# A new order for the comparisons, merges and transpositions behind the expert choices, and buffers of their own width for the narrow comparisons

## The edit

Three things are done together. `FIRST_ORDER` takes the tiles for `ga` and `gm` as 0 to 5, then 8 to 31, and last 6 and 7, in place of 0 to 31. The first six comparisons, which are one to six tiles wide, get buffers of their own (`seen`), so that only later ones (`ahead`, four in turn) wait for a merge. The comparisons of the tiles 14 to 19 go from ScalarE to VectorE, which then has 8, 9 and 14 to 31. And `PLAN` puts the words in another order: the flags `uf` of tiles 8 and 9 come after four more comparisons in place of six, nine merges come together behind the third set's `line`, and the last `spread` stands behind two `tr` and two `gm` with no `ga` between, where it stood behind three `tr`, two `ga`, one `pd` and four `gm`.

```diff
--- before.py
+++ after.py
@@ -90,15 +90,15 @@
 kv*2 q_rope gate kv cx fold kv q_rope glu*2 kr kr_fold kv_T glu*2 q_rope_T q_abs kv_T q_abs fold kr_T q_abs
 proj_s*2 q_abs proj_s*2 scores proj_s*2 probs_T*2 out_lat*2 proj_s out_lat*2 value*4 fold proj_a*2 proj_s proj_a*2
 own proj_a gains proj_a*11 gains mix_T out*16 norm h_T h_rep  peer*4 gains*2 peer*2 keys exp peer*3 spread peer
-keys line ga*2 exp ga*2 peer*3 spread gm*4 ga*6 gm*2 uf peer keys line gm*2 ga*2 exp gm*2 ga*2 uf peer*2 spread
-gm*2 uf ga*2 gm*2 keys line ga*2 exp uf gm*2 tr ga tr pd ga tr gm*2 spread line pd fo uf gm*2 uf dot ga*2 uf tr pd
-fo dot ga*2 uf gm*2 tr pd fo dot ga*2 uf gm*2 tr pd fo dot ga*2 uf gm*2 tr pd fo dot ga*2 uf gm*2 tr pd fo dot ga*2
-uf gm*2 pd fo dot gm*2 fo dot gelu dot same weigh dot same mg dot flag take dot flag same mg turned dot flag dot
-flag put same mg dot same mg dot gelu same mg dot flag weigh same mg dot flag same mg dot flag mg take same dot
-flag turned same mg vrow dot put same mg vrow dot same flag mg vrow dot same mg vrow dot gelu same flag mg vrow*2
-take weigh same mg turned vrow put same flag mg vrow*2 same mg take vrow same flag mg turned vrow put same mg vrow
-same flag mg vrow same mg take vrow same flag mg turned vrow put same mg vrow same flag mg flag mg take turned put
-vrow*16 norm
+keys line ga*2 exp ga*2 peer*3 spread ga*4 uf peer keys line ga exp gm*9 ga*2 uf peer*2 ga spread gm ga*2 uf*2 keys
+line gm*2 exp tr gm*2 tr spread line pd gm*2 ga*2 uf ga*2 uf dot tr pd fo gm*2 ga*2 uf dot tr pd fo gm*2 ga*2 uf
+dot tr pd fo gm*2 ga*2 uf dot tr pd fo gm*2 ga*2 uf dot tr pd fo gm*2 ga*2 uf dot tr pd fo gm*2 ga*2 uf dot pd fo
+gm*2 ga*2 fo gm*2 dot gelu dot same weigh dot same mg dot flag take dot flag same mg turned dot flag dot flag put
+same mg dot same mg dot gelu same mg dot flag weigh same mg dot flag same mg dot flag mg take same dot flag turned
+same mg vrow dot put same mg vrow dot same flag mg vrow dot same mg vrow dot gelu same flag mg vrow*2 take weigh
+same mg turned vrow put same flag mg vrow*2 same mg take vrow same flag mg turned vrow put same mg vrow same flag
+mg vrow same mg take vrow same flag mg turned vrow put same mg vrow same flag mg flag mg take turned put vrow*16
+norm
 """
 
 def schedule():
@@ -190,7 +190,9 @@
 NEXPERT = NKEY * NKEY
 FAR = 4.0 * NEXPERT
 SWEPT_BY_VECTOR = {n for n in range(17, TILES, 2)}
-FIRST_BY_VECTOR = {8, 9, *range(20, TILES)}
+FIRST_ORDER = [*range(AHEAD + 2), *range(FIRST, TILES), *range(AHEAD + 2, FIRST)]
+FIRST_NTH = {n: i + 1 for i, n in enumerate(FIRST_ORDER)}
+FIRST_BY_VECTOR = {8, 9, *range(14, TILES)}
 
 
 def sweep(n, h):
@@ -201,8 +203,9 @@
 SWEEPS = [x for x in PIECES if sweep(*x)[0] < sweep(*x)[1]]
 SWEPT = {x: 1 + sum((y[0] in SWEPT_BY_VECTOR) == (x[0] in SWEPT_BY_VECTOR) for y in SWEEPS[:q])
          for q, x in enumerate(SWEEPS)}
-FIRST_SWEPT = {n: sum((m in FIRST_BY_VECTOR) == (n in FIRST_BY_VECTOR) for m in range(1, n + 1))
-               for n in range(1, TILES)}
+FIRST_SWEPT = {n: sum((m in FIRST_BY_VECTOR) == (n in FIRST_BY_VECTOR) for m in FIRST_ORDER[1:FIRST_NTH[n]])
+               for n in FIRST_ORDER[1:]}
+FIRST_DIAG = {n: i + 1 for i, n in enumerate([n for n in FIRST_ORDER if n < FIRST])}
 GROUPS = 2 + (TILES - HALF_T) // 4
 
 LAST_CARRY = next(n for n, s in enumerate(STEPS) if s == ("carry", SC - 1))
@@ -276,7 +279,8 @@
         b_in, c_in = bc_in[:, 0:2], bc_in[:, 2:4]
         z_own = at("z_own", 160, [P, STILES, 2, TO])
         same = [at(f"same{i}", kib, [P, P * HALF_T]) for i, kib in enumerate((160, 198.5, 72))]
-        seen = [at(f"seen{i}", 80 + 4 * i, [P, P * FIRST]) for i in range(AHEAD)]
+        seen = [at(f"seen{i}", kib, [P, P * (i + 1)]) for i, kib in enumerate((72, 72.5, 73.5, 75, 77, 160))]
+        ahead = [at(f"ahead{i}", 80 + 4 * i, [P, P * FIRST]) for i in range(AHEAD)]
         flipped = [at(f"flipped{i}", kib, [P, KC, P]) for i, kib in enumerate((72, 144))]
         dots = [at(f"dots{i}", 70 + i / 2, [P, P]) for i in range(2)]
         picks = at("picks", 176, [P, TILES * P])
@@ -465,6 +469,13 @@
 
             before = [y for y in range(x) if flip_bank[y] is flip_bank[x]]
             return before[-1] + 1 if before else 0
+
+        def seen_of(n):
+            return seen[n] if FIRST_NTH[n] <= len(seen) else ahead[(FIRST_NTH[n] - len(seen) - 1) % AHEAD]
+
+        def seen_used(n):
+
+            return max(FIRST_NTH[n] - AHEAD, 0) if FIRST_NTH[n] > len(seen) + AHEAD else 0
 
         fold_bank, gelu_bank = small[(USE["norm", 1] + 1) % 2], small_of(("norm", 1))
         dot_bank = [bub[1], fold_bank]
@@ -695,7 +706,7 @@
                         act.activation(picks[:, w], kvb[c][:], ACT.Copy).then_inc(s_lined, 1)
                 elif kind == "ga":
 
-                    n = rest[0]
+                    n = FIRST_ORDER[rest[0]]
                     if n == 0 or n in FIRST_BY_VECTOR:
                         continue
                     w = slice(0, P * min(n, FIRST))
@@ -703,16 +714,18 @@
                     if n == 1:
                         act.wait_ge(s_lined, 2)
                         act.wait_ge(s_later, 1)
-                    if n >= AHEAD:
-                        act.wait_ge(s_added, n - AHEAD + 1)
-                    act.activation(seen[n % AHEAD][:, w], picks[:, w], ACT.Square,
+                    if seen_used(n):
+                        act.wait_ge(s_added, seen_used(n))
+                    act.activation(seen_of(n)[:, w], picks[:, w], ACT.Square,
                                    bias=pick_m[:, n // PER, n % PER:n % PER + 1], scale=2.0).then_inc(s_near, 1)
                     act.wait_ge(s_near, FIRST_SWEPT[n])
-                    act.activation(seen[n % AHEAD][:, w], seen[n % AHEAD][:, w], ACT.Relu, bias=1.0, scale=-1.0,
+                    act.activation(seen_of(n)[:, w], seen_of(n)[:, w], ACT.Relu, bias=1.0, scale=-1.0,
                                    accum_out=count[:, n, 1:2]).then_inc(s_seen["A"], 1)
                 elif kind == "tr":
                     i = rest[0]
-                    if i >= 2:
+                    if i == 0:
+                        act.wait_ge(s_added, len(seen))
+                    elif i >= 2:
                         act.wait_ge(s_made, i - 1)
                     for c in range(4):
                         m = 4 * i + c
@@ -1254,22 +1267,22 @@
                                       ALU.mult).then_inc(s_own_g, 1)
                 elif kind == "ga":
 
-                    n = rest[0]
+                    n = FIRST_ORDER[rest[0]]
                     mine = pick[:, n // PER, n % PER:n % PER + 1]
                     if n % PER == 0:
                         dve.wait_ge(s_pick, 2 * (n // PER) + 2)
                     if n == 0:
                         dve.wait_ge(s_lined, 2)
                         dve.wait_ge(s_later, 1)
-                    if n >= AHEAD and (n < FIRST or n in FIRST_BY_VECTOR):
-                        dve.wait_ge(s_added, n - AHEAD + 1)
+                    if seen_used(n) and (n < FIRST or n in FIRST_BY_VECTOR):
+                        dve.wait_ge(s_added, seen_used(n))
                     if n < FIRST:
                         w = slice(P * n, P * (n + 1))
-                        dve.scalar_tensor_tensor(seen[n % AHEAD][:, w], picks[:, w], mine, earlier[:], ALU.is_equal,
+                        dve.scalar_tensor_tensor(seen_of(n)[:, w], picks[:, w], mine, earlier[:], ALU.is_equal,
                                                  ALU.mult, accum_out=count[:, n, 0:1]).then_inc(s_first, 1)
                     if n in FIRST_BY_VECTOR:
                         w = slice(0, P * min(n, FIRST))
-                        dve.tensor_scalar(seen[n % AHEAD][:, w], picks[:, w], mine, None, ALU.is_equal, ALU.add,
+                        dve.tensor_scalar(seen_of(n)[:, w], picks[:, w], mine, None, ALU.is_equal, ALU.add,
                                           accum_out=count[:, n, 1:2]).then_inc(s_seen["D"], 1)
                 elif kind == "uf":
 
@@ -1328,7 +1341,7 @@
                     n = 2 * rest[0]
                     w = slice(n, n + 2)
                     if n < FIRST:
-                        dve.wait_ge(s_first, n + 2)
+                        dve.wait_ge(s_first, FIRST_DIAG[n + 1])
                     else:
                         dve.wait_ge(s_diag, n + 2 - FIRST)
                     for m in (n, n + 1):
@@ -1716,14 +1729,14 @@
                     if n % PER == 0:
                         pe.wait_ge(s_own_g, n // PER + 1)
                     if n < FIRST:
-                        pe.wait_ge(s_first, n + 1)
+                        pe.wait_ge(s_first, FIRST_DIAG[n])
                     if n:
                         pe.wait_ge(*first_swept(n))
                     c1 = P * min(n + 1, FIRST)
                     for j in range(-(-c1 // QUARTER)):
                         c = min(c1 - QUARTER * j, QUARTER)
                         last = pe.matmul(bub[0][32 * j:32 * (j + 1), 0:c], own_g[:, n, :],
```

(2 more changed lines are left out.)

## The program it belongs to

```python
def peer_ffn(h, w_pq, sub_keys, u_tab, v_tab):
...
    q = (h @ w_pq).reshape(Bsz, S, PEER_HEADS, 2, PEER_KEY_HALF)
    s = jnp.einsum('bshcd,hcnd->bshcn', q, sub_keys).astype(jnp.float32)
    v1, i1 = lax.top_k(s[..., 0, :], K)
    v2, i2 = lax.top_k(s[..., 1, :], K)
    cand = (v1[..., :, None] + v2[..., None, :]).reshape(Bsz, S, PEER_HEADS, K * K)
    top, pos = lax.top_k(cand, K)
    expert = (jnp.take_along_axis(i1, pos // K, axis=-1) * N_KEYS
              + jnp.take_along_axis(i2, pos % K, axis=-1))
    gate = jax.nn.softmax(top, axis=-1)
...
        u = u_tab[et]
        act = jax.nn.gelu(jnp.einsum('td,tkd->tk', xt, u))
        return jnp.einsum('tk,tkd->td', gt * act, v_tab[et])
...
def reference(x, ...):
    h = layer_norm(x, ln_in_g, ln_in_b)
    for l in range(DEPTH):
        y = hybrid_mixer(h, ...)
        h = layer_norm(DEEPNORM_ALPHA * h + y, ln_mix_g[l], ln_mix_b[l])
        y = peer_ffn(h, w_peer_q[l], peer_sub_keys[l], peer_u[l], peer_v[l])
        h = layer_norm(DEEPNORM_ALPHA * h + y, ln_ffn_g[l], ln_ffn_b[l])
    return h
```

## Where the time went without the edit

| | before |
|---|---|
| median of 3 runs | 622.17 us (621.9 to 623.89) |
| the profiled execution | 624.84 us; span of its slowest core 623.0 us |
| spans of the cores | 614.7 to 623.0 us |
| busy, share of the span | TensorE 77%, VectorE 40%, ScalarE 31%, GpSimd 30% |
| moved by DMA | 195.29 MB, mean 313 GB/s |
| the chain that ended last | TensorE 39%, DMA 24%, VectorE 14%, ScalarE 12% |

### Profiler output for the unedited kernel

One profiled execution on the slowest core, in us unless ns is written; L12 is line 12 of the kernel. 1 busy time (PEld: TensorE's weight loads), 2 busy tenths in 40 slices (PEclk: granted clock), 3 DMA queues, 4 the chain that ended last, 5 costly groups with the idle time before them and its releaser, 6 DMA issues.

```text
span 623.0 us, 8118 instructions; the slowest of 8 cores (614.7 to 623.0 us)
## 1 busy us (share of the span) xinstructions
PE 480.6 (77%) x3108; PEld 214.7 (34%) x3108; DVE 246.3 (40%) x727; ACT 191.2 (31%) x320; POOL 189.3 (30%) x253
## 2 busy tenths in 40 slices
PE   0899679999899698977666668796589366896595
PEld 0543224456444235441100023454367211231042
DVE  6831000057992102000000024775369995972002
ACT  2601213002301352110000022377935599741000
POOL 2299898500162200000000010323122754453320
PEclk9999879999899999896555566666879755699588
DMA  8999999999999999999999999999835899999992
GB/s 253 323 337 341 338 323 331 341 333 333 328 337 336 342 330 327 346 331 341 339 335 329 339 334 342 335 333 325 268 120 192 264 323 333 342 328 339 317 341 88
DMA packets 28185, 195.29 MB, mean 313 GB/s; under 512 B 4086, under 2 KB 4214, under 8 KB 4511
## 3 DMA queue, kind: packets, MB, share of 16 engines
q1 hardware_dynamic: 18432, 131.89, 63.4%
q0 software_dynamic: 9216, 61.50, 29.6%
q10 hardware_dynamic: 498, 1.37, 0.8%
HBM read 200.10 MB, written 0.26 MB: 322 GB/s over the span
## 4 chain that ended last, share of the span: by engine, by line
PE 39%; DMA 24%; DVE 14%; ACT 12%; issue 8%; POOL 3%; POOLq 0%; ACTq 0%; DVEq 0%
DMA extra<-in_stream 11%; PE bank L1452 9%; PE bank L1440 8%; DMA ring<-in_stream 6%; PE bank L1462 4%; DMA extra<-in_experts,rest_of 4%; ACT same L749 3%; ACT same L756 3%; DVE seen L1272 2%; DVE ring L1289 2%; ACT seen L708 2%; POOL ring L880 1%; PE bank L1627 1%; PE bank L1542 1%; PE bank L1434 1%
## 5 line engine op out<-in xcount | busy, mean ns | idle before, releaser
L1440 PE MATMUL bank<-ring,hT 128*32 128x512 f32 x376 | 54.7, 676 | 7.6 <-DMA ring<-in_stream 7.0
L1452 PE MATMUL bank<-ring,hT 128*128 128x512 f32 x128 | 58.6, 613 | 1.8 <-DMA ring<-in_stream 1.7
L1789 PE MATMUL bank<-same,own_w 128*32 128x512 f32 (+2 forms) x184 | 40.8, 752 | 23.2 <-ACT same L756 21.2
L845 POOL IOTA later<- 128x128 f32 x1 | 0.2, 238 | 153.0 <-ACT hT L671 153.0
L1001 DVE TENSOR_TENSOR ssm_m<-bank,bb_rows 128x512 f32<-128x512 f32 x16 | 10.3, 684 | 67.4 <-PE bank L1542 67.3
L1452 PEld LDWEIGHTS bank<-ring,hT 128*128 128x128 f32 x128 | 24.6, 196 | 34.3 <-issue 33.2
L749 ACT ACTIVATE same<-picks,pick_m 128x2048 f32<-128x2048 f32 (+11 forms) x23 | 29.3, 1304 | 10.8 <-PE bank L1789 7.8
L530 ACT ACTIVATE dev<-dev 128x2 f32<-128x2 f32 (+2 forms) x5 | 1.0, 203 | 102.5 <-DVE dev L1071 100.3
L1289 DVE SCALAR_TENSOR_TENSOR ring<-ring,h_rep 128x2048 f32<-128x2048 f32 x14 | 32.0, 2288 | 0.1
L1830 PE MATMUL bank<-ring,sum_w 128*32 128x512 f32 x144 | 26.0, 726 | 7.6 <-DMA ring<-in_experts,rest_of 7.5
L880 POOL DMA_INDIRECT ring<-in_experts,rest_of x18 | 19.5, 1082 | 32.6 <-issue 22.7
(11 more groups left out here) (374 smaller groups left out, 918.3 us busy)
## 6 DMA issues: line engine op xcount, KB each, us to landing
ring<-in_stream SPq DMA_DIRECT2D x93, 1024.0 KB, 24.1
extra<-in_stream SPq DMA_DIRECT2D x29, 1024.0 KB, 32.9
x<-in_x SPq DMA_DIRECT2D x2, 1024.0 KB, 8.4
bc_in<-in_ssm_bc SPq DMA_DIRECT2D x1, 1024.0 KB, 15.3
keysT<-in_keysT ACTq DMA_DIRECT2D x1, 1024.0 KB, 11.8
ring<-in_kr SPq DMA_DIRECT2D x1, 512.0 KB
ring<-in_experts,rest_of POOLq DMA_INDIRECT x18, 14.2
out<-res SPq DMA_DIRECT2D x1, 256.0 KB, 3.0
```

Of the source, the lines that this page charges most:

```text
L1440: last = pe.matmul(o, source[stage](k), w[:, 512 * j:512 * (j + 1)], start=p == 0, stop=p == parts - 1)
L1452: last = pe.matmul(o[t][:], hT[:, 4 * p + j, t * P:(t + 1) * P], w[:, 512 * j:512 * (j + 1)], start=p == 0 and j == 0, stop=p == 3 and j == 3)
L1789: last = pe.matmul(o[32 * j:32 * (j + 1), c:wide], own_w[:, n - FIRST, :], piece[:, at_ + c:at_ + wide], start=n == FIRST, stop=n == first ...
```

## Timing with the edit

Change in run time: -3.1%.

| | changed kernel |
|---|---|
| median | 604.32 us (600.7 to 605.06), beside 622.04 us for the kernel before |
| ratio to the kernel before | 0.9694, 95% interval 0.9657 to 0.9732 |
| the profiled execution | 600.7 us; span of its slowest core (core 2) 598.8 us |
| busy, share of the span | TensorE 79%, VectorE 42%, ScalarE 30%, GpSimd 32% |
| moved by DMA | 195.34 MB, mean 326 GB/s |

What follows compares the result with a forecast made beforehand. The prediction took the order in which row gathers can be issued as the bound before 490 us. 12 us earlier minus 5.7 us of comparisons on VectorE gave about 6.5 us net, so 615.5 us, range 609 to 621.

Steps and rivals of the forecast that it cites:

- the time is set by how early gathers can be issued: Between the last projection and the expert gathers' second half, gather issue order binds; time saved before 490 us reaches the end.
- the last spread comes about 12 us earlier: Fourth set of choices: spread behind two transpositions without comparisons, about 9 us; earlier flags and buffers, 2 to 4; together 12.
- the comparisons cost VectorE 5.7 us: Six comparisons go from ScalarE to VectorE: four behind the spread cost 5 us, two narrow ones about 0.7 us.
- the place of the spread is the lever: VectorE idles 14.57 us for the spread behind three transpositions and four merges on TensorE; its new place brings about 9 us.
- The way to the other side: Rival: the spread comes no earlier, and 5 us of comparisons load a full VectorE; 627 us, chance of slower 0.08.

Runs made afterwards that it cites:

- run 31: Not a follow-up run: "run" is a verb here; the two narrow comparisons, of tiles 6 and 7, come 31 us behind the first dot product.

## Looking back

### Why the prediction was wrong

All distances "from the first spread" are counted from the first set's `spread` and are medians of the eight cores.

**The main cause of the outcome.** In the kernel before, ScalarE did six comparisons of 2.2 us each, 13 us in all, ahead of its copy for the fourth set's keys and ahead of and between its copies for the transpositions; the transpositions, the merges, the last spread, the flags of four tiles and the free slots of the gathers all waited behind them, and with them the DMA engines. The chain of work that ended last passes through all six of them in the trace of before (core 2; start, length, engine and what it wrote; `seen` is a comparison, `flipped` a copy for a transposition, `idx` what VectorE makes of the spread):

```profile
423.89 1.16 ACT seen L708
...
426.22 1.05 ACT seen L708
...
433.92 1.03 ACT seen L708
...
436.14 1.05 ACT seen L708
...
438.55 0.49 ACT flipped L720
...
441.59 1.15 ACT seen L708
...
443.91 0.49 ACT flipped L720
...
448.06 1.15 ACT seen L708
...
450.38 0.49 ACT flipped L720
...
454.92 0.16 DVE idx L1242
```

The change gives these six to VectorE, which stood idle there. With the changed kernel's order and buffers, but these comparisons back on ScalarE, the kernel took 626.42 us against 627.66 us of the kernel before (0.9986, 0.9957 to 1.0015): no gain is left that can be measured. With the move alone, in the order of before, it took 616.1 us (0.9802, 0.9742 to 0.9862), about two thirds of the change's 0.9694.

**That the time is set by how early gathers can be issued: right.** In core 2 DMA was busy 0.23 of 450 to 460 us before and 0.87 after, and the bytes are nearly the same; the last gather went out 16.3 us earlier, counted from the first spread, and the time fell by 17.7 us. No kernel in which the first dot product or the transpositions stayed late was much faster. With the comparisons moved and the spread ahead of all three transpositions, the first dot product came 10.9 us earlier than before, but the transpositions came 8.4 us later, the last gather only 2.4 us earlier, and the ratio was 0.9941: it is the gathers that count, not the dot product.

**That the last spread comes about 12 us earlier: mis-sized.** This is the term that failed; it came 18.9 us earlier (63.8 to 44.9 us after the first spread). 3.2 us were won by the third spread, as forecast (2 to 4); the other 16 us, forecast at 9, are the stretch between the third and the fourth. I read VectorE's idle 14.57 us before the last spread as the place of that spread in TensorE's order, and took off only part of it, since two transpositions stayed ahead of it. But transpositions follow each other quickly once ScalarE copies them without comparisons in between (in core 2 their copies began at 438.5, 443.8 and 450.3 us before, and at 424.6 and 428.0 us after), so nearly all of the wait went (1.59 us left). And in core 2 VectorE also waited 5.4 us for the fourth keys, behind two further comparisons on ScalarE; that wait stood in the trace, and I did not count it as a term. It is 0.2 us after the change.

**That the comparisons cost VectorE 5.7 us: near in size, in part by luck, and wrong in what it meant.** The forecast was 5 us for four comparisons behind the last spread and 0.7 us for two narrow ones. The spread came 18.9 us and the first dot product 13.5 us earlier, a difference of 5.4 us. Four comparisons of 1.20 us are 4.8 us of it, and most of the rest is a wait of 0.46 us between them; the two narrow ones, of the tiles 6 and 7, run 31 us behind the first dot product (469.5 and 438.0 us in core 2) and have no part in it. And I put the move down as a price only. On ScalarE it takes away 13 us, and it is this that made the gain possible. Net, I forecast 12 - 5.7 = 6.3, rounded to 6.5 us, and measured 18.9 - 5.4 = 13.5 us at the first dot product. The last gather moved by a further 3 us (16.3 us). That goes with slots that are free earlier: the 23rd gather moved 16.5 us.

**That the place of the spread is the lever: wrong.** With the spread alone put ahead of the three transpositions, it came 12.9 us earlier and the kernel took 626.91 us against 627.66 us (0.9995): VectorE waited 14.4 us for ScalarE's comparison in place of 14 to 15 us for the spread. With the spread put there and the six comparisons moved, the kernel was slower (0.9941) than with the comparisons moved alone (0.9802), as TensorE then stood idle for the choices and the transpositions came late. What its new place behind two transpositions gives once the comparisons are off ScalarE was not measured by itself; a place ahead of all three costs 1.4%.

**The way to the other side (627 us, a full VectorE that pays for more comparisons): did not come.** VectorE was busy 4.92 us of 440 to 460 us in core 2 before and 19.58 us after. It is full there after the change, but with dot products and comparisons that had waited before; it had the room.

**What stays open.** The move alone gives 0.9802 and the whole change 0.9694; the rest, about 1%, comes from order and buffers together with the move. The third spread's 3.2 us belong to it: they are there also with the comparisons back on ScalarE (28.9 us after the first spread), and the buffers alone give 1.5 us of them. How the remainder divides between the nine grouped merges (they stand behind the third set's keys and the second set's `line`), the tiles 6 and 7 put last and the spread behind two transpositions was not measured. TensorE's granted clock rose too: from 440 to 450 us in core 2 it was 0.72 before, 0.64 with the new order but the comparisons on ScalarE, 0.83 with the move alone and 1.00 after the change. TensorE was busy 7.35, 5.97, 8.49 and 10.00 of these 10 us. No run tells how much of the gain came through the clock. Nor was it shown why the profiled execution of after was already 4.8 us ahead at its first spread.

### What to carry to other kernels

When an engine waits long for an instruction, ask what stands ahead of that instruction on every engine in its chain, and count the busy time of the helper in between: here TensorE's queue looked like the cause and ScalarE's was. Here a comparison of 2.2 us moved to an idle engine that needs 1.2 us for it was not a price but the gain, since others waited behind the slow one. The chain of work that ended last showed this ahead of the change: all six comparisons stood in it. Reordering alone turned one wait into another of the same length, and the spread put ahead of its operands held up what stood behind it.

### What the runs showed that I had not expected

A change that does nothing by itself can be part of a gain: the new order and buffers gave 0.9986 without the moved comparisons, and 0.9694 with them, where the moved comparisons alone gave 0.9802. A near relative of that order did harm: the spread put ahead of all the transpositions gave 0.9995 without the moved comparisons, and 0.9941 with them. Both fit queues that run in order. The Trainium skill ("PSUM — Partial Sum Buffer", section "Engine vs sequencer instructions") says that the queues of ScalarE and VectorE are strictly first in, first out, and that matmuls start in program order; the traces agree: VectorE stood 14.4 us at a flag that waited for ScalarE while a dot product stood behind it.
